# Eleven dense products as seven half-size products each, and a norm taken by halves of the tokens, in a fused inference layer on one core

## The chip, the cores and the metric

One of the eight cores of a Trainium2 chip runs the kernel; the other cores are idle. The metric is the device time of one execution in microseconds (us), the median of repeated runs. A core has TensorE (PE in the profile, its weight loads as PEld), VectorE (DVE), ScalarE (ACT), GpSimd (POOL), SyncE (SP) and 16 DMA engines.

## The reference, cut to what matters

The layer works on 1024 latent and 128 context tokens, T = 1152 in all, with 1024 channels. A first part (norm, input projections, a two-way recurrent scan in 16 heads, a short gated convolution) gives two arrays of 1152 x 1024, here x_a (the scan branch) and x_b (the convolution branch), and two gates. What follows is dense, all of it in float32, and it is this that the change touches:

```python
y_a = x_a @ w_pa
y_b = x_b @ w_pb
out = (gate_a * y_a + gate_b * y_b) @ w_o
x = x + gt1 * out
xn = rms_norm(x, norm2_g) * (1 + sc2) + sh2
x = x + gt2 * (square(relu(xn @ w_ff1)) @ w_ff2)     # w_ff1: 1024 x 4096, w_ff2: 4096 x 1024
y = rms_norm(x, final_norm_g)
```

Counted in products of 1152 x 1024 with 1024 x 1024, the dense part is eleven of them: pb, pa, wo, and four times f1 and f2.

## The kernel before, in words

Activations lie with channels on the partitions, as 8 tiles of 128 channels x 1152 tokens, and the tokens are taken in G = 3 groups of GN = 384 columns. A float32 operand is split in two parts of the rounded type fp32r, hi = round(x) and lo = x - hi, and a product is the sum of three matmuls: hi x hi, hi x lo, lo x hi.

**Weights.** SP loads blocks of 128 x 1024 (512 KB) into four ring slots. ACT's `high` (L1552, its copy at L1559) rounds a block to its hi part; POOL's `low` (L736, its subtraction at L739) makes the lo part, a tensor_tensor of 128x1024 whose two inputs and output lie in SBUF; SP loads the next block into the slot when the lo part is done (L639).

**PE.** `wave3` (L1210) takes one block: for each of the 3 token groups it waits for a free bank and issues 8 x 3 matmuls of 384 columns (4 x 3 for the second FFN product), each with its own weight load of 128 x 128. All matmuls of the dense part go through `mm` (L775). `first_wave` (L1227) and `first_hidden` (L1256) take the contraction tile by tile for the first block after a new input. Eleven products are 11 x 576 = 6336 matmuls. Six PSUM banks are used in rotation.

**VectorE.** The lo parts of the activations are SBUF to SBUF subtractions (L2042 for x_b and x_a, L2037 for the mixed branch, L2081 for the normalised input, L2095 for the hidden layer). Results come out of PSUM with one operand in PSUM: L2052 and L2056 with the gate, L2071 and L2117 with gain and residual, L2103 with the relu. L2105 squares in SBUF.

**The second norm** stands between wo and f1: squares on ACT (L1585), sums on VectorE, three matmuls with ones (each shown as two records, `gbank<-gts,ones` and `bank<-gts,ones`), square root on ACT, one reciprocal of 128x1152 (L2077), then eight tiles scaled (L2084), shifted (L1592), rounded (L1596) and split (L2081).

**The end.** The last e of the FFN is taken token group by token group; `final_tile` (L1279) transposes a tile of 128 tokens to token rows, `final_root` and `final_norm` (L1625, L2120) apply the last norm, and SP stores it. Tiles 6 to 8 come after the last matmul.

The order of work on each engine is written out by hand; each engine runs its own program in order and the semaphores tie them together. Ahead of the dense part, SP's list of the last scan steps holds a load of x_b per step that waits for the one before (L625, L626), loads of a bonus row (L594) and stores of x_a (L618, L635).

## Time and profile before

| | us |
|---|---|
| three runs | 2813.74, 2814.54, 2826.76 (median 2814.54) |
| the profiled execution: its span, from first to last instruction | 2809.6 |
| median of the runs less that span | 4.9 |
| busy in the span: PE, PEld, DVE, ACT, POOL | 2697.5, 2547.6, 1474.7, 844.6, 833.3 |
| dense part, first matmul to the end of the last | 1643.6 to 2792.6 |

The profiled execution has no time of its own beside its span. The span is read as three parts: prologue and projections up to about 1000 us, the scans up to 1643.6 us, the dense part and 17 us of output behind it. PE's busy time is that of a pipelined engine: what a matmul costs is read from the number of them in a stretch in which PE never waited.

### The profile page before, as it was taken

What the parts mean: (1) busy time and instruction counts of PE and PEld (TensorE: products, weight loads), DVE (VectorE), ACT (ScalarE), POOL (GpSimd) and SP (SyncE); (2) the same over time, 40 slices, a digit from 0 to 9 for tenths busy, and PEclk for the clock granted to TensorE, in tenths of its full rate; (3) what the DMA queues carried; (4) which work ended last, traced back from release to release, by engine and by line L of the source; (5) the groups of instructions that cost most, each with busy time, mean ns of one, the idle gap of its engine ahead of it and who ended that gap; (6) DMA issues with size and microseconds to landing.
All of it is one profiled execution on the core that took longest, in us unless ns stands there. A gap on an engine that the chain in (4) does not pass through costs nothing.

```text
span 2809.6 us, 65299 instructions
## 1 busy us (share of the span) xinstructions
PE 2697.5 (96%) x27766; PEld 2547.6 (91%) x27766; DVE 1474.7 (52%) x2774; ACT 844.6 (30%) x1547; POOL 833.3 (30%) x898
## 2 busy tenths in 40 slices
PE   4999999999999989999999989999799999999998
PEld 3899999999999977888888879998799999999997
DVE  4355585575664836876666642532633333333334
ACT  3434334244343323333333421111411111111113
POOL 1222233222222335555555522222122121121213
PEclk9999999999999989999999999999899999999999
DMA  7342533425425354445444552212111111111101
GB/s 311 102 141 72 180 88 125 144 83 161 138 69 180 90 176 127 142 133 147 134 135 136 155 203 80 88 56 75 34 45 38 45 38 44 45 37 45 45 31 68
DMA packets 276315, 293.86 MB, mean 105 GB/s; under 512 B 76128, under 2 KB 215776, under 8 KB 275936
## 3 DMA queue, kind: packets, MB, share of 16 engines
q1 hardware_dynamic: 268400, 259.26, 29.9%
q0 software_dynamic: 5904, 24.12, 2.3%
q10 hardware_dynamic: 1760, 6.82, 0.6%
q8 instruction: 196, 3.21, 0.5%
q14 instruction: 55, 0.45, 0.1%
HBM read 198.76 MB, written 91.36 MB: 103 GB/s over the span
## 4 chain that ended last, share of the span: by engine, by line
PE 93%; issue 2%; DVE 2%; DMA 1%; POOL 1%; ACT 1%; SPq 0%; DVEq 0%; POOLq 0%; ACTq 0%
PE gbank L775 26%; PE bank L775 24%; PE inv L775 23%; PE ser L775 17%; PE inv L977 1%; DMA ring<-in_wblocks 1%; PE bank L960 1%; DVE xr L1712 1%; DVE gmat L1885 0%; POOL wsp L739 0%; PE ser L1285 0%; DVE xb L2128 0%; SPq L454 0%; POOL xn_lo L665 0%; ACT xn_raw L1629 0%
## 5 line engine op out<-in xcount | busy, mean ns | idle before, releaser
L739 POOL TENSOR_TENSOR wsp<-ring,wsp 128x1024 fp32r<-128x1024 f32 x85 | 208.7, 2455 | 813.4 <-ACT wsp L1559 789.8
L659 POOL TENSOR_TENSOR wsp<-ring,wsp 128x1024 fp32r<-128x1024 f32 x67 | 205.1, 3061 | 666.3 <-ACT wsp L1347 666.3
L775 PE MATMUL gbank<-xn_hi,wsp 128*128 128x384 f32 x1312 | 348.9, 339 | 18.9 <-DVE xn_lo L2081 17.6
L775 PE MATMUL bank<-xn_hi,wsp 128*128 128x384 f32 x1312 | 346.6, 338 | 2.9 <-issue 2.5
L775 PE MATMUL inv<-xn_hi,wsp 128*128 128x384 f32 x1312 | 343.4, 337 | 0.8 <-issue 0.8
L775 PEld LDWEIGHTS gbank<-xn_hi,wsp 128*128 128x128 f32 x1312 | 240.7, 189 | 23.2 <-issue 16.0
L775 PEld LDWEIGHTS bank<-xn_hi,wsp 128*128 128x128 f32 x1312 | 239.8, 189 | 2.6 <-POOL wsp L739 0.7
L775 PEld LDWEIGHTS inv<-xn_hi,wsp 128*128 128x128 f32 x1312 | 238.1, 188 | 1.8 <-POOL wsp L659 1.1
L775 PE MATMUL ser<-xn_hi,wsp 128*128 128x384 f32 x816 | 218.5, 341 | 6.0 <-POOL xn_lo L665 6.0
L1559 ACT ACTIVATE wsp<-ring 128x1024 fp32r<-128x1024 f32 x85 | 89.5, 1053 | 443.6 <-PE inv L775 364.5
L775 PE MATMUL gbank<-xn_lo,wsp 128*128 128x384 f32 x656 | 221.9, 338 | 0.0
L775 PE MATMUL bank<-xn_lo,wsp 128*128 128x384 f32 x656 | 221.5, 338 | 0.0
L775 PE MATMUL inv<-xn_lo,wsp 128*128 128x384 f32 x656 | 220.5, 336 | 0.0
L1885 DVE TENSOR_TENSOR gmat<-gbank,gmask 128x1024 f32<-128x1024 f32 x144 | 175.6, 1220 | 49.5 <-PE gbank L775 48.7
L775 PE MATMUL gbank<-ub 64*64 64x128 f32 (+1 forms) x3456 | 182.4, 315 | 7.4 <-DVE gmat L1885 6.7
L775 PE MATMUL bank<-mix_lo,wsp 128*128 128x384 f32 x832 | 160.2, 335 | 1.0 <-POOL wsp L769 1.0
L775 PE MATMUL gbank<-mix_lo,wsp 128*128 128x384 f32 x832 | 160.8, 336 | 0.0
L775 PE MATMUL inv<-mix_lo,wsp 128*128 128x384 f32 x832 | 160.1, 335 | 0.0
L775 PEld LDWEIGHTS ser<-xn_hi,wsp 128*128 128x128 f32 x816 | 150.0, 189 | 8.9 <-POOL xn_lo L665 7.1
L1604 ACT ACTIVATE mix_lo<-gts 128x384 fp32r<-128x384 f32 x96 | 50.5, 526 | 323.2 <-DVE gts L2105 323.2
L775 PEld LDWEIGHTS bank<-mix_lo,wsp 128*128 128x128 f32 x832 | 145.6, 188 | 1.4 <-POOL wsp L769 1.4
L775 PEld LDWEIGHTS gbank<-mix_lo,wsp 128*128 128x128 f32 x832 | 146.0, 188 | 0.0
(397 smaller groups left out, 5504.9 us busy)
## 6 DMA issues: line engine op xcount, KB each, us to landing
ring<-in_wblocks SPq DMA_DIRECT2D x195, 512.0 KB, 4.1
ub<-op_d SPq DMA_DIRECT2D x144, 256.0 KB, 2.8
op_d<-ar SPq DMA_DIRECT2D x32, 576.0 KB, 5.4
op_d<-bk SPq DMA_DIRECT2D x32, 576.0 KB, 6.2
vb<-v_d SPq DMA_DIRECT2D x144, 64.0 KB, 3.1
xt_d<-xt_s POOLq DMA_DIRECT2D x8, 576.0 KB, 6.8
x_d<-zero SPq DMA_DIRECT2D x8, 576.0 KB, 6.8
v_d<-vn SPq DMA_DIRECT2D x8, 576.0 KB, 6.8
```

The source lines that it names most:

```text
L659: GT(wsp[s % 2][1][:], ring[(N_ADA_RING + s) % RING][:], wsp[s % 2][0][:].bitcast(F32), ALU.subtract).then_inc(S["wsplit_lo"], 1)
L739: nc.gpsimd.tensor_tensor(wsp[b % 2][1][:], ring[(N_MIX0 + b) % RING][:], wsp[b % 2][0][:].bitcast(F32), ALU.subtract).then_inc(S["wl_ok"], 1)
L775: return nc.tensor.matmul(out, lhsT, rhs, start=start, stop=stop)
L960: ins = nc.tensor.transpose(banks[3][:, y * P:(y + 1) * P], ub[v % LOADS][:, y // 2, 2 + y % 2, :], ident[:])
L977: ins = nc.tensor.transpose(inv[:, 0, x * P:(x + 1) * P], xt[:, place_of(v), :, :].rearrange("p h t -> p (h t)"), ident[:])
L1559: A(wsp[b % 2][0][:], ring[slot][:], ACT.Copy).then_inc(S["wh_ok"], 1)
L1604: A(hid_hi[:, s, cols(cg)], hsq[:, (G * s + cg) % 2, :], ACT.Copy).then_inc(S["hhi_ok"], 1)
L1712: ins = V.tensor_scalar(xr[:, c % 2, a:b], banks[1 + n % TURNS][:, a - cg * GN:b - cg * GN], mul1[:, c, kind:kind + 1], mods[:, c, kind:ki ...
L1885: V.tensor_tensor(gmat[v % SETS][:, d, :, :, :].rearrange("p h x t -> p h (x t)"), gbank[:, :, :], gmask[:, d:d + 1, :].to_broadcast([P, 2 ...
```

## The change

Each of the eleven products is cut in halves in all three directions: TH = 576 tokens, 512 output channels, 512 contraction channels. A quadrant of the activations is 4 tiles of 128x576, one of the weights is 4 tiles of 128 contraction channels x 512. In place of eight half-size products there are seven (Strassen's scheme in Winograd's form), in the order 2, 1, 6, 5, 3, 7, 4. Sums are carried in PSUM: ops 2, 1 and 7 start an accumulation, the others add onto the banks that the op before left. All eight banks are used, one per group; a group is 128 output channels x 288 tokens, 4 x 3 matmuls of 288 columns. So an op is 8 groups, 96 matmuls, and the dense part 77 ops, 7392 matmuls.

Per unit of seven ops, each engine then has:

- POOL: `w_low`, 4 per op, 28 in all, 128x512; `w_sum_out`, sums of weight quadrants, 4 each for ops 2, 6, 5, 7, 4, 20 in all, 128x512; `first_sums`, 4 sums of activations of 128x576 for op 3, put behind the last `w_low` of op 5. All read and write SBUF.
- VectorE: `a_parts`, sums of activation quadrants of 128x576 in SBUF (8 for op 6, 4 for op 5, 8 for op 3, 4 for op 7) and `a_low`, 4 per op, 128x576 in SBUF; reads of PSUM in pieces of 128x288 (`add_out`, `gated_out`, `gained_out`); `finish`, 4 per finished quadrant of 128x576 in SBUF: relu and square for f1 (quadrants 11, 22, 21), the gate for pb (11, 22, 21), gate and sum of the branches for pa (8 for 11, 22, 21; 4 for 12).
- ACT: `a_high` and `w_high`, 4 each per op, and `copy_out` for ops 2, 6, 5 of pb, pa and f1 and op 3 of f1.
- SP: one raw copy of each weight quadrant; the next unit's quadrant is loaded when the last sum or lo part that reads it is done.

In the order of the programs VectorE does `a_parts(q + 1)` and then the reads of op q. The sums for op q + 1 wait until PE has ended op q - 1, and the weights of group pair m of op q + 1 until PE has ended the same pair of op q.

The second norm is taken in two halves of the tokens while PE does ops of wo and the first of f1: squares, sums, six matmuls with ones to 96 rows, root, a reciprocal of 96x6, and a spread by six matmuls; then 8 scales of 128x576 for each half. The final tiles 0 to 3 go between the groups of the last op, tiles 4 to 8 behind it. Near the end of the scans SP loads three quadrants (3 MB) in one go in step 6 of the last pair, and the fourth earlier, in place of ring blocks.

```diff
+TH = T // 2
+GH = TH // 2
+KH = KT // 2
+HW = KH * P
+ORDER = (2, 1, 6, 5, 3, 7, 4)
+DENSE = ["pb", "pa", "wo"] + ["f1", "f2"] * 4
+PRODUCTS = len(ORDER) * len(DENSE)
+QUAD_OF = {2: "11", 1: "11", 6: "21", 5: "22", 3: "12", 7: "22", 4: "21"}
+OPENS = (2, 1, 7)
 ...
 @@ sync
+                if (p, j) == (PAIRS - 1, 6):
+                    sp.wait_ge(S["ada_full"], 4 * PAIRS)
+                    quads_in(0, "21")
+                    quads_in(0, "11")
+                    quads_in(0, "12")
 ...
 @@ gpsimd
+            def w_sum_out(n):
+                (q, m), s = divmod(n, KH), n % 4
+                u, op = product_of(q)
+                if op not in SUMMED_W:
+                    return
+                if op in (5, 7, 4) and q:
+                    pool.wait_ge(S["o_full"], 2 * KH * (q - 1) + 2 * m + 2)
 ...
+            def w_low(n):
+                pool.wait_ge(S["wh_ok"], n + 1)
+                GT(w_lo[n % 4][:], w_source(n), w_hi[n % 4][:].bitcast(F32), ALU.subtract).then_inc(S["wl_ok"], 1)
+            def first_sums(q):
 ...
+                pool.wait_ge(S["o_full"], 2 * KH * (q - 1))
+                pool.wait_ge(S["al_ok"], KH * (number(u, 1) + 1))
+                for k in range(KH):
+                    GT(a_sum[(KH * q + k) % (2 * KH)][:], plane(x, "11", k), plane(x, "12", k), ALU.add).then_inc(S["ap_ok"], 1)
+            w_sum_out(0)
+            for n in range(KH * PRODUCTS):
+                if n + 1 < KH * PRODUCTS:
+                    w_sum_out(n + 1)
+                w_low(n)
+                q, m = divmod(n, KH)
+                if m == KH - 1 and product_of(q)[1] == 5:
+                    first_sums(q + 1)
 ...
 @@ tensor
+            def group(q, g):
+                (m, th), n = divmod(g, 2), KH * q
+                op = product_of(q)[1]
+                if q:
+                    read_out(q - 1, g)
+                pe.wait_ge(S["wl_ok"], n + m + 1)
 ...
+                for k in range(KH):
+                    if g == 0:
+                        pe.wait_ge(S["al_ok"], n + k + 1)
+                    s = (n + k) % (2 * KH)
+                    chain(o, hi[:, k, :], a_hi[s][:, to], op in OPENS and k == 0, False)
+                    chain(o, hi[:, k, :], a_lo[s][:, to], False, False)
+                    ins = chain(o, lo[:, k, :], a_hi[s][:, to], False, k == KH - 1)
+                ins.then_inc(S["o_full"], 1)
 ...
 @@ vector
+            def a_parts(q):
+                u, op = product_of(q)
+                x = x_of[DENSE[u]]
+                if op in SUMMED_A and op != 3:
+                    dve.wait_ge(S["o_full"], 2 * KH * (q - 1))
 ...
+                    elif op == 3:
+                        dve.wait_ge(S["ap_ok"], KH * u + k + 1)
+                        ch.step(V.tensor_tensor(o, o, plane(x, "21", k), sub))
+                        steps[k] = ch.n
 ...
+                for k in steps:
+                    o = a_sum[(KH * q + k) % (2 * KH)][:]
+                    after(steps[k])
+                    V.tensor_tensor(o, o, plane(x, "11" if op == 6 else "22", k), sub).then_inc(S["as_ok"], 1)
+                for k in range(KH):
+                    a_low(q, k)
```

## Rows read from the trace of the kernel before

**Rows 1.** The page: span, busy time of each engine, chain of waits by engine.
```profile
span 2809.6 us, 65299 instructions
...
PE 2697.5 (96%) x27766; PEld 2547.6 (91%) x27766; DVE 1474.7 (52%) x2774; ACT 844.6 (30%) x1547; POOL 833.3 (30%) x898
...
PE 93%; issue 2%; DVE 2%; DMA 1%; POOL 1%; ACT 1%; SPq 0%; DVEq 0%; POOLq 0%; ACTq 0%
```

**Rows 2.** Windows: stretch, length, busy (instructions) PE, PEld, DVE, ACT, POOL, clock, DMA, GB/s.
```profile
1643.60:1945.00 301.40, 295.89 (x1663) 295.32 (x1664) 108.14 (x146) 53.71 (x66) 75.34 (x55) 0.99 0.30 105
1945.00:2000.00 55.00, 33.38 (x152) 29.36 (x151) 35.77 (x27) 27.98 (x32) 5.79 (x3) 0.81 0.07 20
2000.00:2740.00 740.00, 739.78 (x4267) 739.46 (x4265) 268.99 (x511) 110.16 (x156) 143.37 (x60) 1.00 0.13 42
```

**Rows 3.** Timeline of PE, first and last matmuls of the dense part: start, length.
```profile
1643.63 0.66 PE L775 MATMUL gbank<-xb_hi,wsp 128*128 128x384 f32 x1 [10.97 <-POOL wsp L739]
...
2788.16 4.40 PE L775 MATMUL inv<-mix_lo,wsp 128*128 128x384 f32 x24
2792.40 0.82 PE L1285 MATMUL ser<-ident,x 128*128 128x128 f32 x6
```

**Rows 4.** Timeline of PE in the scans: matmuls of 2 columns with full weight loads.
```profile
1222.46 1.05 PE L775 MATMUL bank<-sel,mrow 128*128 128x2 f32 x8
```

**Rows 5.** Groups of VectorE instructions by form in the dense part: busy, mean ns.
```profile
L2095 DVE TENSOR_TENSOR mix_lo<-gts,mix_lo 128x384 fp32r<-128x384 f32 x96 | 52.9, 551 | 1.0
L2117 DVE SCALAR_TENSOR_TENSOR x<-gbank,mods,x 128x384 f32<-128x384 f32 x56 | 34.5, 617 | 68.1 <-PE gbank L775 68.1
L2037 DVE TENSOR_TENSOR mix_lo<-mix_raw,mix_hi 128x384 fp32r<-128x384 f32 x24 | 26.6, 1109 | 28.2 <-ACT mix_hi L1579 28.1
L2117 DVE SCALAR_TENSOR_TENSOR x<-bank,mods,x 128x256 f32<-128x256 f32 x28 | 13.5, 484 | 40.9 <-PE bank L775 40.9
L2042 DVE TENSOR_TENSOR xa_lo<-xa,xa_hi 128x1152 fp32r<-128x1152 f32 x8 | 10.2, 1353 | 0.7 <-ACT xa_hi L1572 0.7
```

**Rows 6.** Groups of POOL and of ACT instructions by form.
```profile
L690 POOL TENSOR_TENSOR lm<-ltc,offm 128x128 f32<-128x128 f32 x144 | 59.3, 433 | 5.6
L769 POOL TENSOR_TENSOR wsp<-ring,wsp 128x1024 fp32r<-128x1024 f32 x11 | 26.4, 2397 | 32.2 <-ACT wsp L1623 32.2
...
L1559 ACT ACTIVATE wsp<-ring 128x1024 fp32r<-128x1024 f32 x84 | 88.4, 1053 | 437.6 <-PE inv L775 364.5 <-PE bank L775 73.1
L1604 ACT ACTIVATE mix_lo<-gts 128x384 fp32r<-128x384 f32 x96 | 50.5, 526 | 323.2 <-DVE gts L2105 323.2
```

**Rows 7.** Timeline of VectorE and POOL around one subtraction of the mixed branch.
```profile
1764.28 2.52 DVE L2037 TENSOR_TENSOR mix_lo<-mix_raw,mix_hi 128x384 fp32r<-128x384 f32 x1 [0.16 <-ACT mix_hi L1579]
...
1763.93 2.46 POOL L739 TENSOR_TENSOR wsp<-ring,wsp 128x1024 fp32r<-128x1024 f32 x1 [2.70 <-ACT wsp L1559]
```

**Rows 8.** The same two engines while x_a is split.
```profile
1754.57 3.89 DVE L2042 TENSOR_TENSOR xa_lo<-xa,xa_hi 128x1152 fp32r<-128x1152 f32 x3
...
1756.62 4.10 POOL L739 TENSOR_TENSOR wsp<-ring,wsp 128x1024 fp32r<-128x1024 f32 x1 [18.11 <-ACT wsp L1559]
```

**Rows 9.** The same two engines: a VectorE read of PSUM inside a POOL instruction.
```profile
2051.34 0.62 DVE L2117 SCALAR_TENSOR_TENSOR x<-gbank,mods,x 128x384 f32<-128x384 f32 x1 [1.34 <-PE gbank L775]
...
2050.39 2.41 POOL L739 TENSOR_TENSOR wsp<-ring,wsp 128x1024 fp32r<-128x1024 f32 x1 [8.50 <-ACT wsp L1559]
```

**Rows 10.** The same two engines in the scans: a SCALAR_TENSOR_TENSOR from SBUF.
```profile
1283.17 0.57 DVE L1970 SCALAR_TENSOR_TENSOR yf<-yf,pl,fbon 128x128 f32<-128x128 f32 x1
1283.78 0.35 DVE L1973 SCALAR_TENSOR_TENSOR yf<-yf,pl,bank 128x128 f32<-128x128 f32 x1
...
1282.77 0.82 POOL L710 TENSOR_TENSOR tt<-xt,ttm 64x128 f32<-64x128 f32 x2
```

**Rows 11.** Timeline, SP's loads of x_b; then a window, columns as in rows 2.
```profile
1619.57 0.43 SPq L626 DMA_DIRECT2D xb<-xb_d  x1
...
1624.77 0.43 SPq L626 DMA_DIRECT2D xb<-xb_d  x1
...
1660.00:1680.00 20.00, 20.00 (x116) 20.00 (x115) 2.32 (x5) 1.13 (x2) 5.81 (x4) 1.00 0.77 299
```

**Rows 12.** Timeline of PE: one transposed tile at the end.
```profile
2792.40 1.03 PE L1285 MATMUL ser<-ident,x 128*128 128x128 f32 x8
```

More of the change, by code:

```diff
@@ L179, with product_of, number, groups @@
 TAIL = [(PAIRS - 1, FIN_ORDER[i], NC * (PAIRS - 1) + i) for i in range(4, NC)]
+def product_of(q):
+    u, i = divmod(q, len(ORDER))
+    return u, ORDER[i]
+def number(u, op):
+    return len(ORDER) * u + ORDER.index(op)
+def groups(q):
+    return LAST_GROUPS if q == PRODUCTS - 1 else range(2 * KH)
+def filled_at(q, g):
+    return 2 * KH * q + list(groups(q)).index(g) + 1
+def reader(q):
+    u, op = product_of(q)
+    if DENSE[u] in ("wo", "f2"):
+        return "D"
+    if op in (2, 6, 5):
+        return "A"
+    return "A" if op == 3 and DENSE[u] == "f1" else "D"
+class Reads:
+    def __init__(self):
+        self.at, done = {}, {"A": 0, "D": 0}
+        for q in range(PRODUCTS):
+            e = reader(q)
+            for g in groups(q):
+                done[e] += 1
+                self.at[q, g] = (e, done[e])
+RD = Reads()
+SUMMED_A = {6: 0, 5: 1, 3: 2, 7: 3}
+SUMMED_W = {2: 0, 6: 1, 5: 2, 7: 3, 4: 4}
+def a_sums(q, k):
+    u, op = product_of(q)
+    return KH * (len(SUMMED_A) * u + SUMMED_A[op]) + k + 1
+def w_sums(q, m):
+    u, op = product_of(q)
+    return KH * (len(SUMMED_W) * u + SUMMED_W[op]) + m + 1
+class Finals:
+    def __init__(self):
+        self.at, n = {}, 0
+        for u, kind in enumerate(DENSE):
+            for quad in {"pb": ("11", "22", "21"), "pa": ("11", "12", "22", "21"), "f1": ("11", "22", "21")}.get(kind, ()):
+                for m in range(KH):
+                    n += 1
+                    self.at[u, quad, m] = n
+FN = Finals()
+F1_UNITS = [u for u, kind in enumerate(DENSE) if kind == "f1"]
 class Chain:
@@ L635, in _ @@
                 sp.dma_start(xa_d[q, :, c * C:(c + 1) * C], yf[q % 2][:, c * C:(c + 1) * C]).then_inc(S[f"xa_out{q % 2}"], 16)
[L636 to L639 removed]
+            for q in range(2):
+                sp.wait_ge(S[f"xa_out{q}"], 16 * UNITS // 2)
@@ L1625, in final_root @@
+            for q in range(PRODUCTS - 1):
+                period(q)
             def final_root(t):
@@ L2110, in _, with after @@
[L2110 to L2118 removed]
+            def after(n):
+                dve.wait_ge(S["dve_chain"], n)
@@ new lines, in read_out @@
+            def read_out(q, some=range(2 * KH)):
+                u, op = product_of(q)
+                kind = DENSE[u]
+                if kind in ("wo", "f2"):
+                    for g in some:
+                        gained_out(q, g)
+                elif reader(q) == "D":
+                    for g in some:
+                        if op == 3:
+                            gated_out(q, g)
+                        else:
+                            add_out(q, g)
+                        if g % 2 and g > 1:
+                            finish(q, g // 2 - 1)
+                    finish(q, KH - 1)
```

818 lines of the change are left out of this document (459 added, 359 removed).

## The prediction

> **What bounds the kernel now.** I read the page first: TensorE is busy for 96% of the span and makes up 93% of the chain that ended last [rows 1]. That is no proof for each stage, so I went to the windows of the part that the change touches. From 2000 to 2740 us PE did not wait at all: 740.0 us hold 4267 matmuls of 384 columns, 173.4 ns each, at the full clock of 2.4 GHz (1.00), while VectorE was busy 36% and POOL 19% of the time [rows 2]. The second norm is the one large hole: of the 55 us from 1945 to 2000 PE worked 33.4, at a mean clock of 0.81 [rows 2]. The dense part goes from 1643.6 to 2792.6 [rows 3], 1149.0 us; its 6336 matmuls at 173.4 ns are 1098.7, so 50 us are waits, cold matmuls, norm and tiles. Nothing ahead of 1600 us is touched and only SP's list right after it. So the question is: do seven products in place of eight shorten PE's work, and can the other engines feed it at the new pace?
>
> **PE's own work.** It removes 6336 matmuls and adds 7392 of 288 columns. 384 columns at 2.4 GHz are 160 ns, so the measured 173.4 holds 13.4 over the columns. The trace has no stream of 288. If the 13.4 is a cost per matmul, one of 288 takes 133.4 ns; if it is in proportion, 130.1. I take 133.4, since each matmul keeps its own weight load: an op of 96 is 12.81 us, a unit of seven 89.7, all eleven units 986.1 (961.7 by the other). The weight load does not forbid it: eight matmuls of 2 columns, each with a full 128x128 load, take 1.05 us [rows 4], at most 131 ns with the tail of the last in it.
>
> The Trainium skill, TensorE: Matmul & The Clock Gate, Back-to-back issue gap, gives columns / 2.4 + 2.5 ns: 162.5 for 384, where the row has 173.4, and 122.5 for 288. The sum below would by it be some 12 us lower: PE sets the pace only in stretch B of wo and f2, which would fall from 51.2 to 48.2 five times, and the slack of 3 that the norm uses would go.
>
> **What feeds PE.** This is where I see the cost. A VectorE subtraction of 128x384 with both inputs in SBUF began 0.35 us after a POOL subtraction and took 2.52 us [rows 7], where the same form takes 0.551 alone [rows 5]; it ended 0.41 us after POOL (its 384 elements at 0.96 a ns are 0.40). The mean over the 24 of that line is 1.109, twice the time alone [rows 5]. The other order: POOL began at 1756.62 while VectorE was at x_a, which ended at 1758.46, and POOL ended at 1760.72, 2.26 us later [rows 8], against 2.40 alone [rows 6]. But a VectorE instruction with one operand in PSUM is not touched: 0.62 us inside POOL's 2.41 [rows 9], against 0.617 in the mean [rows 5]. A SCALAR_TENSOR_TENSOR with its inputs in SBUF is: it began in POOL's 0.82, ended 0.15 after it and took 0.57, where the next one, of the same size with one input in PSUM, took 0.35 [rows 10]. So VectorE work with two SBUF inputs and POOL work exclude each other; their times add. The kernel before has little of either. The new one lives on both.
>
> The Trainium skill, SBUF — State Buffer, Who interferes with whom, has this rule and it speaks against the change: such a VectorE instruction and a GpSimd one that reads SBUF block each other for a whole instruction, whichever began first. The rows agree; without the rule and the rows PE's 12.81 us per op would stand for everything, which is rival 1.
>
> **Prices.** POOL 128x512: between 1.13 (half of the 2.26 behind VectorE [rows 8]) and 1.28 (between 0.433 for 128 and 2.397 for 1024 columns [rows 6]); I take 1.18, nearer the first, because most of them will queue behind VectorE. The 128x576 ones 1.33 (1.27 to 1.44). VectorE 128x576 in SBUF: from 0.551 for 384 and 1.353 for 1152 [rows 5] 0.75 alone; three in a row of 1152 take 3.89 [rows 8], a step of 1.27, 0.08 under one alone, so 0.67 in a row; behind POOL 0.41 + 192 / 0.96 = 0.61. I take 0.64. Reads of 128x288 from PSUM (about 0.52, between those of 256 and 384 columns [rows 5], less 0.08 in a row) can run while POOL works and are costed at nothing: 56 x 0.44 is 25 us of a unit in which VectorE's SBUF work is 33. If they come late, a bank is used again only 7 groups, 11.2 us, later.
>
> **A unit, by what must be ready.** Sums for the next op can't start before the op before the present one has ended, so nothing is done far ahead. I count in two stretches.
>
> A, while PE runs ops 1, 6, 5 (38.4 us) and until op 3 can start: POOL has the last lo part of op 1, 8 for op 6, 8 for op 5, then the 4 first sums, and one lo part of op 3: 18 x 1.18 + 4 x 1.33 = 26.6. VectorE has 12 + 8 + 12: 32 x 0.64 = 20.5. Together 47.0 against 38.4: PE stands 8.6 us, most of it ahead of op 3, whose sums stand behind `first_sums`.
>
> B, ops 3, 7, 4 and the next 2 (51.2 us): POOL 30 x 1.18 = 35.4, VectorE 20 x 0.64 = 12.8, together 48.2: PE sets it.
>
> So wo and each f2 take 47.0 + 51.2 = 98.2. f1 and pb have `finish`: 4 more in A, 49.6, 8 more in B, 53.3: 102.9. pa has 8 in A, 52.1, and 20 in B, 61.0: 113.1. Sum: 5 x 98.2 + 5 x 102.9 + 113.1 = 1118.6.
>
> **The norm.** 14 sums and 16 scales on VectorE in SBUF, 30 x 0.64 = 19.2, less the 3.0 that B leaves in wo: 16.2. The hole of 21.6 us [rows 2] goes, and with it the cold clock; the two halves stand for a few us for root and spread, which lie in the same backlog.
>
> **Start, end, DMA.** POOL makes two weight sums before the first lo part, 3 x 1.18 for one of 2.4: +1.5 with its wait behind VectorE. SP issues 3 MB in one go ahead of the x_b loads, each of which waits for the one before [rows 11]; at 299 GB/s [rows 11] that is 10 us in a queue with steps of 5.2 us, and bonus rows and x_a stores stand behind it: +3 (0 to 8). The last op has four tiles among its groups, 4 x 1.03 [rows 12] = 4.1; five tiles behind it against three, but VectorE and ACT had begun, so the 17 us of the end stay. Weights are 4 MB a unit, 47 GB/s, loaded in time except perhaps at pb to pa, where gates share the queue: nothing, 5 us if late. ACT's 56 roundings a unit at 0.63 to 0.68 [rows 6] and up to 32 reads at about 0.45 are 51 us of 90: covered. All in all 1118.6 + 16.2 + 1.5 + 3 + 4.1 = 1143.4, 5.6 less than 1149.0. The profiled span of 2809.6 becomes 2804.0; the median of the runs stands 4.9 above the span, so I forecast **2809 us**.
>
> With the low prices (1.13, 1.27, 0.615; 0 for SP) the sum is 1103, 2769 us; with the high ones (1.28, 1.44, 0.67; 8) 1215, 2880 us. About 0.5% (14 us) is what a measurement can tell from no change.
>
> **The rivals.**
> 1. *The two engines share well and PE sets everything.* 986.1 + some 15 (norm matmuls 6, start 4.5, tiles 4.1) = 1001: 2666 us. For: POOL and VectorE together did 36 + 19% without harm to PE [rows 2]; against: the exclusion is in every row of its kind that I looked at, and 52 POOL and 52 VectorE instructions per unit are 95 us at my prices. Chance 0.13.
> 2. *The exclusion costs more* (slower). The place is POOL's list around op 5: w sums, lo parts, then four first sums in order, with VectorE waiting for these and op 3 behind it. The price is POOL's 128x512. Each 0.01 us more is 4.2 us in the kernel (22 POOL instructions in 5 units, 52 in 6). From 1.19 on the change is no gain, from 1.23 it is a loss over 0.5%; at 1.28 it gives 2880. For: alone they take 1.28; waits between engines only add. Against: POOL's start overlaps VectorE's end [rows 8]. Chance 0.31.
> 3. *It costs less*: 1.13 to 1.17, 2769 to 2800 us, if hand-overs leave nothing idle. 0.28.
> 4. *A matmul of 288 columns takes as long as one of 384*, because what makes the 13.4 ns is the weight side: 7392 x 173.4 = 1282, + 15: 2962 us. Against: the loads' own pace [rows 4]. 0.03.
> 5. My forecast, within 0.5% either way: 0.25.
>
> Cases 2, 3 and 5 are one mechanism, 0.84 of the chance, with 2769 to 2880 as its range. To hold 8 in 10, the range reaches toward rival 1: 2710 to 2880. Faster by over 0.5%: 0.13 + 0.28 = 0.41; within: 0.25; slower: 0.31 + 0.03 = 0.34.
>
> **What would show it.** In the profile after: PE's pace in an undisturbed stretch, 96 matmuls in 12.8 us (12.5 or 16.6 by the others); PE idle before ops 3 released by `a_low` of VectorE, 5 to 9 us a unit; VectorE's 128x576 in SBUF with means well above 0.75 and POOL's 128x512 above 1.28, since each holds its wait; the unit of f2 near 98 us, of f1 near 103, of pa 113; no hole at the norm. It is wrong if PE's waits in the dense part add up to under 50 us, or if what PE waits for is a DMA.

## The result, and the profile after

The changed kernel takes **2870.15 us** (median of four runs, 2867.09 to 2874.10), the kernel before 2820.65 on the same chip (four runs, 2813.74 to 2830.64): 1.018 times as long, 95% interval 1.015 to 1.021. It is slower by 1.8%, where 2809 and "faster" as the likeliest sign were forecast; the time lies inside the range of 2710 to 2880.

The page of the changed kernel, in the parts that [rows 1] show of before:

```profile
span 2865.3 us, 68940 instructions
...
PE 2614.3 (91%) x28864; PEld 2460.4 (86%) x28864; DVE 2023.9 (71%) x3272; ACT 1101.6 (38%) x2132; POOL 1508.7 (53%) x1341
...
PE 68%; DVE 14%; POOL 8%; ACT 3%; issue 3%; DMA 2%; SPq 1%; DVEq 0%; ACTq 0%; POOLq 0%
```

PE's share of the chain went from 93% to 68%, and VectorE and POOL now hold 22% of it. The windows, with the columns of [rows 2]: the dense part, one `f2` unit, the `f1` unit ahead of it, then the first `f1` and `wo`, between which the norm lies.

```profile
1645.48:2848.29 1202.81, 1042.09 (x7474) 1034.16 (x7475) 976.76 (x1218) 465.37 (x861) 923.32 (x569) 0.93 0.15 52
2325.67:2428.24 102.57, 93.55 (x674) 92.88 (x673) 91.97 (x131) 34.45 (x56) 85.60 (x55) 0.95 0.13 42
2219.89:2325.67 105.78, 91.86 (x675) 91.45 (x673) 76.81 (x83) 46.37 (x92) 81.38 (x51) 0.94 0.12 41
1989.21:2117.23 128.02, 100.88 (x697) 99.90 (x697) 96.87 (x110) 61.39 (x119) 86.43 (x53) 0.87 0.10 34
1870.53:1989.21 118.68, 100.43 (x697) 98.97 (x697) 99.25 (x141) 41.49 (x69) 77.32 (x48) 0.91 0.14 46
```

The dense part takes 1202.8 us against 1149.0 before [rows 3]. In an ordinary unit (an `f1` or `f2` away from the norm and from the end) VectorE and POOL together show 158 to 178 us of busy time in 103 to 106: each one's durations hold its waits for the other. What PE waited for in this part (line, time in all, times, longest):

```profile
PE gbank L1411 <- POOL w_lo L946: 109.6, 14, 12.7
PE gbank L1411 <- DVE r L2363: 20.4, 10, 2.6
PE ser L970 <- DVE r L2390: 19.3, 2, 10.3
PE gbank L1411 <- ACT r L1763: 12.2, 5, 2.8
PE gbank L1411 <- DVE r L2307: 8.4, 1, 8.4
```

The fourth of these lines names the wrong engine. It is PE's wait ahead of op 5 in pb and in the `f1` units. In one of the latter ScalarE had copied out the bank that PE wants 4.7 us before PE went on at 2260.95; what ended 0.1 us before PE's start is POOL's lo part:

```profile
2259.53 1.32 POOL L946 TENSOR_TENSOR w_lo<-w_sum,w_hi 128x512 fp32r<-128x512 f32 x1 [3.10 <-ACT w_hi L1753]
```

The second line is what it says: ten waits, among them those ahead of ops 1 and 5 of each `f2` unit, end when VectorE has read a bank that PE wants to use again. This read stands in VectorE's program behind the next op's lo parts. Ahead of op 5 of an `f2` unit:

```profile
2362.54 7.16 DVE L2271 TENSOR_TENSOR a_lo<-a_sum,a_hi 128x576 fp32r<-128x576 f32 x4
2369.63 1.05 DVE L2363 SCALAR_TENSOR_TENSOR r<-gbank,mods,r 128x288 f32<-128x288 f32 x3
```
```profile
2370.19 0.40 PE L1411 MATMUL gbank<-a_hi,w_hi 128*128 128x288 f32 x1 [2.15 <-DVE r L2363]
```

PE's own pace is as forecast: where nothing holds it, 96 matmuls of 288 columns take 12.7 us, 132.3 ns each. From the starts of the first matmuls of each op, an `f2` unit is 15.1, 14.4, 15.0, 17.6, 15.1, 12.7, 12.7 us in the order 2, 1, 6, 5, 3, 7, 4, and an `f1` unit 12.7, 12.7, 15.6, 24.1, 15.1, 12.7, 12.7. The time between op 5's start and op 3's is where PE stands most: 88.4 us in 11 stalls ahead of op 3 and 31.4 in 11 ahead of op 5, of some 175 in all.

Groups of VectorE (L2271 to L2363) and POOL by form, busy and mean ns of one, from 1645 to 2840 us:

```profile
L2271 DVE TENSOR_TENSOR a_lo<-r,a_hi 128x576 fp32r<-128x576 f32 x128 | 200.8, 1626 | 69.5 <-ACT a_hi L1734 69.5
...
L2291 DVE TENSOR_TENSOR a_sum<-a_sum,r 128x576 f32<-128x576 f32 x44 | 71.7, 1688 | 53.9 <-POOL a_sum L955 53.9
...
L2298 DVE TENSOR_TENSOR a_sum<-a_sum,r 128x576 f32<-128x576 f32 x88 | 60.5, 745 | 0.0
...
L2307 DVE TENSOR_TENSOR r<-inv,r 128x288 f32<-128x288 f32 x36 | 14.6, 443 | 0.0
...
L946 POOL TENSOR_TENSOR w_lo<-raw_w,w_hi 128x512 fp32r<-128x512 f32 x132 | 231.9, 1773 | 113.3 <-ACT w_hi L1753 113.3
...
L931 POOL TENSOR_TENSOR w_sum<-raw_w 128x512 f32<-128x512 f32 x88 | 146.3, 1663 | 38.3 <-PE gbank L1411 30.4 <-PE inv L1411 3.0 <-PE ser L1411 3.0
...
L955 POOL TENSOR_TENSOR a_sum<-r 128x576 f32<-128x576 f32 x44 | 69.6, 1614 | 0.0
```

The same addition of 128x576 takes 0.745 us where POOL has nothing to do and 1.688 where it has; the read that has one operand in PSUM stays at 0.443. The timeline of the two engines while PE does op 6 of an `f2` unit shows how it comes about (start, length):

```profile
2355.80 6.82 DVE L2288 TENSOR_TENSOR a_sum<-r 128x576 f32<-128x576 f32 x4
...
2358.59 1.65 POOL L931 TENSOR_TENSOR w_sum<-raw_w 128x512 f32<-128x512 f32 x1 [0.15 <-PE gbank L1411]
2360.18 1.82 POOL L946 TENSOR_TENSOR w_lo<-zsum,w_hi 128x512 fp32r<-128x512 f32 x1
2361.96 1.83 POOL L931 TENSOR_TENSOR w_sum<-raw_w 128x512 f32<-128x512 f32 x1
```

POOL's ends lie at 2360.24, 2362.00 and 2363.79, 1.78 us apart, with one VectorE instruction between each two, although VectorE's own follow one another without a gap. At the forecast's prices a pair is 1.18 + 0.64 = 1.82. Where neither engine is held, a step of VectorE is 0.67 us and an instruction of POOL 1.28; 1.78 less 0.67 leaves 1.11 for POOL behind VectorE.

One thing had no term in the sum. Behind a stall PE does not come back at its own pace; the timeline of the first matmuls of an op 3:

```profile
2387.79 0.58 PE L1411 MATMUL gbank<-a_hi,w_hi 128*128 128x288 f32 x1 [4.62 <-POOL w_lo L946]
2388.17 0.44 PE L1411 MATMUL gbank<-a_lo,w_hi 128*128 128x288 f32 x1
2388.41 0.44 PE L1411 MATMUL gbank<-a_hi,w_lo 128*128 128x288 f32 x1
...
2392.86 0.29 PE L1411 MATMUL gbank<-a_hi,w_hi 128*128 128x288 f32 x1
2392.99 0.29 PE L1411 MATMUL gbank<-a_lo,w_hi 128*128 128x288 f32 x1
```

After 4.62 us without work the matmuls start 0.24 us apart, 288 columns at 1.2 GHz, and only after some twenty of them 0.13 apart. The dense part has 375 matmuls spaced at about 240 ns, 107 ns more than the others: 40 us. The mean granted clock of the part is 0.93.

### The profile page after: what moved, and what is told of

Its sections match the earlier page's. It is cut to its first block, busy times and chain, and to the rows that moved or that the text cites. A ratio compares the mean times of both kernels' runs of the same rounds, so it can differ in the third digit from the quotient of the medians.

```text
span 2865.3 us, 68940 instructions
## 1 busy us (share of the span) xinstructions
PE 2614.3 (91%) x28864; PEld 2460.4 (86%) x28864; DVE 2023.9 (71%) x3272; ACT 1101.6 (38%) x2132; POOL 1508.7 (53%) x1341
## 4 chain that ended last, share of the span: by engine, by line
PE 68%; DVE 14%; POOL 8%; ACT 3%; issue 3%; DMA 2%; SPq 1%; DVEq 0%; ACTq 0%; POOLq 0%
PE ser L970 17%; PE gbank L970 12%; PE bank L970 11%; PE inv L970 10%; PE gbank L1411 5%; POOL w_lo L946 5%; PE inv L1411 3%; PE ser L1411 3%; PE bank L1411 3%; DVE a_lo L2271 3%; POOL w_sum L931 3%; DVE a_sum L2291 3%; ACT a_hi L1734 2%; DVE a_sum L2288 2%; DVE r L2336 1%
## 5 line engine op out<-in xcount | busy, mean ns | idle before, releaser
L841 POOL TENSOR_TENSOR wsp<-ring,wsp 128x1024 fp32r<-128x1024 f32 x67 | 205.2, 3062 | 665.4 <-ACT wsp L1513 665.4
L1411 PE MATMUL gbank<-a_hi,w_hi 128*128 128x288 f32 x616 | 202.8, 329 | 151.2 <-POOL w_lo L946 109.6
L946 POOL TENSOR_TENSOR w_lo<-raw_w,w_hi 128x512 fp32r<-128x512 f32 x132 | 231.9, 1773 | 113.3 <-ACT w_hi L1753 113.3
L2271 DVE TENSOR_TENSOR a_lo<-r,a_hi 128x576 fp32r<-128x576 f32 x132 | 205.8, 1615 | 70.5 <-ACT a_hi L1734 70.5
L970 PE MATMUL ser<-xn_hi,wsp 128*128 128x384 f32 x816 | 217.3, 339 | 4.7 <-POOL xn_lo L847 4.7
L946 POOL TENSOR_TENSOR w_lo<-w_sum,w_hi 128x512 fp32r<-128x512 f32 x132 | 198.7, 1509 | 23.1 <-ACT w_hi L1753 22.5
L1411 PE MATMUL gbank<-a_lo,w_hi 128*128 128x288 f32 x616 | 198.6, 322 | 0.0
L1411 PE MATMUL gbank<-a_hi,w_lo 128*128 128x288 f32 x616 | 197.9, 321 | 0.0
L1411 PE MATMUL inv<-a_hi,w_hi 128*128 128x288 f32 x616 | 183.8, 298 | 0.0
L1411 PE MATMUL inv<-a_hi,w_lo 128*128 128x288 f32 x616 | 183.7, 298 | 0.0
L1411 PE MATMUL inv<-a_lo,w_hi 128*128 128x288 f32 x616 | 183.5, 298 | 0.0
```

The costliest lines, as they stand in the source:

```text
L841: GT(wsp[s % 2][1][:], ring[(N_ADA_RING + s) % RING][:], wsp[s % 2][0][:].bitcast(F32), ALU.subtract).then_inc(S["wsplit_lo"], 1)
L946: GT(w_lo[n % 4][:], w_source(n), w_hi[n % 4][:].bitcast(F32), ALU.subtract).then_inc(S["wl_ok"], 1)
L970: return nc.tensor.matmul(out, lhsT, rhs, start=start, stop=stop)
L1411: return nc.tensor.matmul(out, lhsT, rhs, start=start, stop=stop, skip_group_check=True)
L2271: V.tensor_tensor(a_lo[s][:], src, a_hi[s][:].bitcast(F32), sub).then_inc(S["al_ok"], 1)
```

## The experiments

What stands ahead of the dense part is the same in all, yet it ended between 1640 and 1652 us, so beside the time of a run I give the length of its **dense part**, from the first 288-column matmul to the end of the last: 1202.8 us in the changed kernel. "Beside" a time is the kernel before on the same chip. Numbers 1 to 11 have one timed execution each. Four executions of the changed kernel lie within 0.24% of one another, four of the kernel before within 0.6%; conclusions go by differences above that, or by the dense part and the lengths of units. Ordinary units of one kind repeat within 0.3 us in the trace of the changed kernel and within 0.6 in those of numbers 1 and 4 to 6; in the others they differ by up to 5 us.

**1. The weight sums left out.**

```diff
-                    out = w_sum[s][:].rearrange("p k c -> p (k c)")
-                    ins = GT(out, a[:, m, :], b[:, m, :], ALU.subtract)
+                    ins = GT(zsum[:, m, 0:1], a[:, m, 0:1], b[:, m, 0:1], ALU.subtract)
...
-                    src = w_sum[s][:]
+                    src = zsum[:, m, :].rearrange("p (k c) -> p k c", k=KH)
```

> Changed kernel, but POOL's 20 weight sums a unit shrink to one column each, and what they would have given is replaced by a constant (the weight sums are left out, so the products are of other weights; every rounding, lo part, sum of activations, matmul and read-out stays). Exclusion theory (VectorE work with two SBUF inputs and POOL work add up): stretch A of an f2 unit loses 8 x 1.18 us, from 47 to about 38.5, which is PE's own 38.4, B is PE-bound, so f2 units come to 90 to 93 us, f1 to 92 to 95, the kernel to about 2730 (2710 to 2760). Rival 'chain of hand-overs' (the time goes in semaphore steps first sums -> VectorE -> ACT -> VectorE -> POOL, and the weight sums lie beside it): waits before ops 5 and 3 stay at 8 and 3 us, the kernel above 2830.

Measured: 2773.43 us (2820.48 beside), dense part 1112.2. Its window, and VectorE's lo parts, whose number and size are untouched (1626 ns each in the changed kernel):

```profile
1641.75:2753.97 1112.22, 1026.05 (x7474) 1022.43 (x7475) 833.29 (x1218) 465.87 (x861) 629.15 (x569) 0.95 0.16 56
```
```profile
L2274 DVE TENSOR_TENSOR a_lo<-r,a_hi 128x576 fp32r<-128x576 f32 x126 | 121.4, 1019 | 60.0 <-ACT a_hi L1737 60.0
```

90.6 us go, and VectorE's busy time falls by 143 us (976.8 to 833.3) although none of its work was touched: that is the exclusion. The `f2` units are 95.3 to 95.8 us and the `f1` 98.7, above the 90 to 95 expected, and the kernel is 13 us above its range. The stalls ahead of op 5 go nearly whole (31.4 us become 1.6), those ahead of op 1 too (10.0 become 0.8), but 68.4 of the 88.4 us ahead of op 3 stay. So that wait has a cause of its own: all that op 3 needs (two late lo parts and four first sums on POOL, then twelve VectorE instructions) can begin only when op 6 has ended, and it does not fit into op 5's 12.7 us. From op 5's start to op 3's it took 17.4 us in `f2`, where it had taken 17.6 with the weight sums.

**2. The weight sums on VectorE.**

```diff
-            w_sum_out(0)
...
-                if n + 1 < KH * PRODUCTS:
-                    w_sum_out(n + 1)
...
+                    if g % 2 and q + 1 < PRODUCTS:
+                        w_sum_out(KH * (q + 1) + g // 2)
```

(`w_sum_out` itself is the same, with VectorE's add and subtract; it is called in VectorE's `read_out`.)

> Changed kernel, but the 20 weight sums a unit go from POOL to VectorE, each between VectorE's reads of the banks; same computation. VectorE gets MORE work (busy 71% before), POOL less. Exclusion theory: a 128x512 sum costs the shared resource 0.6 us on VectorE in place of 1.18 on POOL, so A falls by 8 x 0.58 = 4.6 and B by 7 us a unit: f2 near 96, f1 near 98, pa near 105, the kernel 2790 to 2815, and VectorE's mean durations fall although it does more. Rival 'VectorE is the engine that is late, its own load counts': 20 more instructions of 0.6 us make the units longer by some 5 us or more, the kernel above 2900.

Measured: 2839.07 us, dense part 1176.4, 26.4 less.

```profile
1644.26:2820.69 1176.43, 1040.31 (x7474) 1031.60 (x7475) 988.07 (x1437) 467.54 (x861) 571.23 (x350) 0.94 0.15 53
```

VectorE has 219 instructions more and its busy time is 11 us longer, while POOL's falls by 352 us. The rival is out: the time fell when VectorE got more to do. The gain is under half of the 55 to 80 us expected. The sums now stand between VectorE's reads and make these late: PE stands 20.2 us ahead of op 6, where it stood 4.2, and eight of these ten waits end with a read of a bank by VectorE.

**3. PE kept at work through the waits.**

```diff
+                if g == 0 and op in (5, 3):
+                    for k in range(KH):
+                        pe.wait_ge(S["al_ok"], n + k + 1)
+                        for _ in range(8):
+                            chain(banks[g][:, :GH], zr[:, 0:1].to_broadcast([P, P]), a_hi[(n + k) % (2 * KH)][:, 0:GH], False, False)
```

> Changed kernel, but ahead of group 0 of ops 5 and 3 PE runs 4 x 8 matmuls of 288 columns with zero weights into the bank (they add zero), eight after each lo part it waits for, so that it is not idle all through the wait; same result. If the 375 matmuls at about 240 ns in place of 133 (1.2 GHz after each stall), some 40 us, count in full: the kernel falls by 20 to 35 us, to 2835 to 2850, with first groups of op 3 at 1.6 us in place of 3.0. Rival: what stands behind a cold group would only wait for VectorE and POOL instead, so the kernel stays at 2865 or more, with longer waits elsewhere.

Measured: 2858.45 us, dense part 1197.3. The product's matmuls at 240 ns fall from 375 to 157 (the expectations of later runs say 169), which is 23 us, and each op 3 takes 12.7 us in place of 15.1. But the dense part is only 5.6 us shorter. (The runs' times differ by 11.7 us, but 3.8 of these lie ahead of the dense part, where nothing was changed, and 3 in the spread of the changed kernel's runs.) What the dense part lacks to the 23 us is filling that lies behind the last lo part, and PE's gain that meets the same VectorE and POOL work: `f1` units fall by 2.7 us, `f2` units rise by 2.5. So both theories hold a part; the slow clock costs 40 us as counted at PE, and I can show only a small part of it as time of the kernel.

**4. ScalarE's order.**

```diff
+                if product_of(q)[1] == 5:
+                    for k in range(3):
+                        copy_out(q, 2 * k)
+                        copy_out(q, 2 * k + 1)
+                        w_high(n + k)
+                    for k in range(KH):
+                        a_high(q + 1, k)
...
```

> Changed kernel, but ScalarE does the first three roundings of op 3's weights (each behind the two copies out of the banks it depends on) ahead of op 3's four activation roundings, not behind; same instructions in another order. If the order is what makes PE wait (POOL's first lo part of op 3 comes only after VectorE's whole part), the wait before op 3 falls by 3 to 5 us a unit and the kernel to 2820 to 2840. If POOL and VectorE are saturated together in stretch A, the lo part only changes its place in the queue: under 1 us a unit, the kernel at 2860 to 2875.

Measured: 2871.60 us, dense part 1204.9: nothing. By kind of unit it is two effects: `f2` units 2.6 us longer, `f1` units 2.6 shorter. In `f2` three lo parts of POOL now take turns with VectorE's last sums, where PE needs one for op 3's start; the two others, 2 x 1.1 to 1.2 us of the shared resource, answer to the 2.6. Why `f1` gains as much was not looked into. The order alone is not what makes PE wait.

**5. The first sums on VectorE.**

```diff
-                if m == KH - 1 and product_of(q)[1] == 5:
-                    first_sums(q + 1)
...
+                if op == 3:
+                    for k in range(KH):
+                        V.tensor_tensor(o, plane(x, "11", k), plane(x, "12", k), add).then_inc(S["ap_ok"], 1)
```

> Changed kernel, but the four first sums of op 3 are made by VectorE in place of POOL; same computation. In the changed kernel POOL and VectorE take turns there (a pair 1.9 us: POOL 1.3 and VectorE 0.6 of it). Exclusion theory: four sums cost 0.67 each on VectorE in place of 1.33 on POOL, 2.7 us less ahead of each op 3: 11 x 2.7 = 29 us, less 4 x 11 x 0.06 of start: the kernel at 2838 to 2848. Rival (VectorE is the late engine there, POOL helps it): 4 x 0.67 more on VectorE, nothing given back: 2870 to 2900.

Measured: 2832.77 us (2815.61 beside), dense part 1168.1: 34.7 less, 3.2 a unit, where 2.7 were expected, and 5 us below the range in time. A sum is cheaper on VectorE even where VectorE is what PE waits for.

**6. The norm's place in the orders.**

```diff
+                if q == 18:
+                    for i in range(KH, KT):
+                        norm_square(0, i)
                 if more:
                     w_high(n + 3)
...
+                if q == 19:
+                    norm_adds(0, range(KH, KT))
                 a_parts(q + 1)
...
-                    else:
-                        norm_scale(0, range(KH, KT))
                     read_out(q, range(KH, 2 * KH))
                     if q == 20:
                         norm_adds(1, range(1, KH))
+                        norm_scale(0, range(KH, KT))
```

> Changed kernel, but the norm's squares and sums stand earlier and its scales later in the orders of ScalarE and VectorE (squares of the first half ahead of the last weight rounding, sums ahead of the next op's activation sums, all reads of the op out of PSUM ahead of the four late scales); same computation. The units of wo and the first f1 cost 38 us above ordinary ones, of which PE stood 19.3 us for the norm's sums (VectorE), the rest at the spread, and at 1.2 GHz behind both. If the place in the two orders is what costs, 10 to 20 us go: the kernel at 2850 to 2860. If the norm's work itself (30 VectorE instructions of 0.64 us in a full unit) is what costs, under 4 us go.

Measured: 2869.94 us, dense part 1203.2: no gain. The `wo` unit is 2.9 us shorter and the first `f1` 3.1 longer: PE's wait for the first half's sums falls from 9.0 to 6.5 us, that for the second half's grows from 10.3 to 13.1. So these moves together do not help; whether another order would, or whether it is the norm's work in a full unit, is not settled.

**7. Op 3's sums made from op 6's.**

```diff
-                        dve.wait_ge(S["ap_ok"], KH * u + k + 1)
-                        ch.step(V.tensor_tensor(o, o, plane(x, "21", k), sub))
+                        t = (KH * q + k) % (2 * KH)
+                        ch.step(V.tensor_tensor(o, a_hi[t][:].bitcast(F32), a_lo[t][:].bitcast(F32), add))
...
+                        V.tensor_tensor(o, plane(x, "12", k), o, sub).then_inc(S["as_ok"], 1)
```

> Changed kernel, but op 3's activation sums are made from op 6's: x12 - (hi + lo of op 6), since x11 + x12 - x21 - x22 = x12 - (x21 + x22 - x11). POOL's four first sums a unit go, VectorE has as many instructions as before (two per sum). Exclusion theory: 4 x 1.33 = 5.3 us less ahead of each op 3, where PE stood 8.0 a unit: the kernel falls by 45 to 60 us, to 2810 to 2825. Rival (the chain of hand-overs VectorE, ScalarE, VectorE, POOL sets the wait, POOL's sums run beside it): 1 or 2 us a unit, the kernel above 2845.

Measured: 2800.12 us, dense part 1131.4, 71.4 less. The stalls ahead of op 3 fall from 88.4 to 14.5 us; those ahead of op 5 grow from 31.4 to 39.0. A unit is 6.5 us shorter for four POOL instructions less, more than their 5.3; behind a shorter stall there is less slow clock as well (250 matmuls at 240 ns for 375, 1.2 us a unit; mean granted clock 0.96 for 0.93). The kernel is 10 us below the range expected. Its dense part is 17.6 us shorter than that of the kernel before, too; its one time is 0.55% below the one beside it, which alone would be no proof.

**8. All of it together.** The weight sums on VectorE, the first of the next op's ahead of the lo parts; op 3's sums from op 6's; op 3's first weight rounding ahead of its activation roundings; the norm as in 6.

> All that the exclusion theory asks for together, same computation: weight sums on VectorE (the one of the next op's first weights ahead of the lo parts), op 3's sums from op 6's, op 3's first weight rounding ahead of its activation roundings on ScalarE, the norm's instructions in the better order. POOL keeps only the 28 lo parts of the weights a unit (34 us), VectorE has 72 instructions in SBUF of 0.6 to 0.67 (46 us) and its reads of PSUM (25 us, which run beside POOL). By the exclusion theory the shared part is 80 us a unit, under PE's 88.9, so only the waits ahead of op 5 and op 3 stay (dependence within one op): units of 92 to 97 us, the kernel at 2745 to 2790. By the rival (VectorE's own load, 71 of 92 us) no better than the weight sums on VectorE alone, 2839.

Measured: 2803.90 us, dense part 1134.4: above the range expected, and no better than number 7 alone. The `f2` units came to 95.7 us as they should, but `f1` units to 99.3, with 21.4 us in op 6. The timeline of POOL and of VectorE there, then PE's first matmul behind it:

```profile
2233.47 9.53 POOL L925 TENSOR_TENSOR w_lo<-w_sum,w_hi 128x512 fp32r<-128x512 f32 x1 [4.64 <-ACT w_hi L1727]
```
```profile
2231.97 2.76 DVE L2273 TENSOR_TENSOR a_lo<-a_sum,a_hi 128x576 fp32r<-128x576 f32 x4
2234.65 1.89 DVE L2259 TENSOR_TENSOR w_sum<-raw_w 128x512 f32<-128x512 f32 x3
2236.45 2.76 DVE L2293 TENSOR_TENSOR a_sum<-a_hi,a_lo 128x576 f32<-128x576 f32 x4
2239.13 2.76 DVE L2303 TENSOR_TENSOR a_sum<-r,a_sum 128x576 f32<-128x576 f32 x4
```
```profile
2243.11 0.58 PE L1385 MATMUL gbank<-a_hi,w_hi 128*128 128x288 f32 x1 [8.55 <-issue]
```

One POOL instruction stays open for 9.53 us. VectorE runs instructions with two SBUF inputs behind one another without a gap until 2241.89, and POOL ends 1.11 us after, its own time: it does not get in between two of them. (Four in 2.76 us at 0.75 each: each starts 0.08 us before the one before it has ended.) The Trainium skill, SBUF — State Buffer, Who interferes with whom, says that the one that started first holds the pair for its whole instruction while the other blocks; that leaves open who is next. In this row it is VectorE, a dozen times over. But it is not so always: in the timeline of the changed kernel above, POOL gets in between each two of VectorE's although these follow without a gap. Counted over the dense parts, POOL was never passed over where its instruction followed its own last one without a pause (182 cases with VectorE busy in that way in the changed kernel, 34 in this one). Where it came after a pause it was passed over in about half of the cases or fewer (27 of 51, 32 of 95). What decides between these is not known.

**9 and 10. Gaps in VectorE's bursts.** Three waits in `a_parts`, in the version of number 7 (with the one rounding earlier) and in that of number 8 (with the norm as in the changed kernel):

```diff
+                if q:
+                    dve.wait_ge(S["wl_ok"], KH * (q - 1) + 1)
                 steps = {}
...
+                if steps:
+                    dve.wait_ge(S["wl_ok"], KH * (q - 1) + 2)
...
+                    dve.wait_ge(S["wl_ok"], KH * (q - 1) + (3 if steps else 2))
                 for k in range(KH):
                     a_low(q, k)
```

> The version with op 3's sums made from op 6's (2800 us), with three waits added on VectorE inside each activation part: ahead of its sums, of its second sums and of its lo parts it waits until POOL's lo parts 0, 1 and 2 of the running op's weights are done; and op 3's first weight rounding ahead of its activation roundings on ScalarE. Same computation. Theory 'a burst starves POOL': a POOL instruction that stands behind VectorE instructions that follow one another without a gap gets in only after the last of them (2.5, 3.9 us in that version), so a gap where PE needs the lo part helps: 2775 to 2795. Rival (the two take turns fairly, the sum of the work counts alone): waits on VectorE only add idle time, 2805 to 2830.

> The version with all weight sums on VectorE and op 3's sums from op 6's (2804 us; there a POOL lo part stood 9.53 us, of which VectorE filled 8.5 with twelve instructions in a row, and PE stood 8.6 us ahead of op 5), with the norm in the changed kernel's order, plus the same three waits on VectorE in each activation part. Same computation. Theory 'a burst starves POOL': PE's 57 us ahead of ops 5 go to under 30, the 9.5 us POOL instructions to under 4, the kernel at 2755 to 2785. Rival (fair turns): the lo part is late because its rounding is late, the kernel at 2800 or more.

Measured: 2794.42 us (dense part 1123.5) and **2763.16 us** (1101.9), 2813.98 beside. Waits added to the busiest engine make the kernel shorter by 32.5 us of dense part in the second; 28 of these lie outside `wo` and the first `f1`, so the norm's other order is not what did it. PE's stalls ahead of op 5 go from 57.4 to 25.4 us. The same POOL instruction as above, in this version (4.19 us, where under 4 was expected), and the window of the whole part:

```profile
2209.32 4.19 POOL L925 TENSOR_TENSOR w_lo<-w_sum,w_hi 128x512 fp32r<-128x512 f32 x1 [4.64 <-ACT w_hi L1727]
```
```profile
1643.00:2745.00 1102.00, 1023.16 (x7475) 1015.69 (x7476) 983.87 (x1438) 468.98 (x863) 521.55 (x307) 0.96 0.16 58
```

In the first of the two the dense part is 8 us shorter and the time 5.7, at the edge of the 5 to 25 expected. There POOL's instruction came in between two of VectorE's in a row of its own 214 times, against 34 in number 8, so there was less to gain; how much of the 8 us is the waits' and how much the earlier rounding's was not separated.

**11. The same waits in the changed kernel alone.**

> Changed kernel, with only the three waits added on VectorE in each activation part (ahead of its sums, its second sums and its lo parts, until POOL's lo parts 0, 1 and 2 of the running op's weights are done); same computation. If POOL's starvation behind VectorE's bursts is a large part of what the changed kernel lost against the forecast: 2840 to 2860. If there the two take turns nearly everywhere (most VectorE instructions of stretch A take 1.8 us in its trace, so POOL already gets in between them) and the sum of the work is what counts: 2865 to 2880, and the waits before ops 5 and 3 stay at 31 and 88 us.

Measured: 2863.09 us (2815.97 beside), dense part 1194.5, 8.3 less: between the two ranges. The stalls ahead of op 3 fall from 88.4 to 65.8 us, and all of PE's idle time in the part by 17, but the matmuls at 240 ns grow from 375 to 455, which takes 8.6 of it back. Ordinary `f1` units are 3.0 us shorter in two cases of three, `f2` 0.6 in two of three (the third is 4 longer), `wo` 2.8 longer. So the bursts are a small part of the 61 us that the forecast missed.

**12 and 13. One more gap, and the filling again.** In VectorE's `read_out` a wait for the next op's lo part 0 ahead of its second weight sum; then that version with 4 x 4 filling matmuls, as in number 3.

```diff
+                    if g == KH - 1 and q + 1 < PRODUCTS:
+                        dve.wait_ge(S["wl_ok"], KH * (q + 1) + 1)
```

> The 2763 us version with one more wait on VectorE: within its reads of an op's banks, ahead of the second of the next op's weight sums, it waits for POOL's lo part 0 of that next op (in the first-feed-forward units three weight sums right behind four lo parts of the activations still kept POOL's instruction open for 4.19 us and PE 3 us ahead of op 5). Same computation. Theory 'a burst starves POOL': 2 to 3 us in each of six units, the kernel 2745 to 2757, 1.02 times as fast as the kernel before. Rival: the wait holds VectorE's own list by as much, 2760 to 2770.

> The version before it in this call, plus 4 x 4 matmuls with zero weights ahead of ops 5 and 3 on PE, behind each lo part it waits for; same result. Where they stood in the changed kernel (4 x 8), the matmuls at 240 ns fell from 375 to 169 and the time by 11.7 us. Here PE's waits are a third as long, so most of the filling comes on top: between 5 us less (the cold matmuls count) and 10 us more (22 x 4 matmuls of 133 ns behind the last lo part are 11.7 us).

Measured: 2766.64 us (2761.18 to 2769.03) and 2765.49 (2765.02 to 2768.48), 2809.01 beside; ratios to the kernel before 0.985 (0.983 to 0.988) and 0.985 (0.983 to 0.987). The dense parts are 1102.3 and 1105.3 us, for 1101.9 in number 10: neither adds to it what can be told from nothing, and the 2745 to 2757 expected of number 12 were missed, as its rival said. The wait moved PE's stalls: ahead of op 5 from 25.4 to 14.9 us, but 12.0 us are new at group 2 of op 3, for POOL's second lo part. As a change to the kernel before, the seven products with the assignment of numbers 12 and 13 are **1.5% faster**, where as first written they are 1.8% slower.

## Why the prediction was wrong

The direction was wrong. The exclusion of the two engines is there at about the price forecast; what failed is the sum made from it, in three places: work was added up over a stretch of three ops though it can be done only within one, the norm was priced by its instructions and not by the path through it, and two terms were put at nothing, the reads of the banks and the slow clock. Point by point:

- **PE's own work**: right. 12.7 us an op against 12.81. The Trainium skill, TensorE: Matmul & The Clock Gate, Back-to-back issue gap, has a formula for the gap of an isolated matmul that gives 122.5 ns for 288 columns; the stream here has 132.3.
- **The exclusion and its prices**: right. A pair takes 1.78 us for 1.82, and instructions with an operand in PSUM are not stretched. Ops 1, 6 and 5 of `f2` took 14.4 + 15.0 + 17.6 = 47.0 us, the forecast's stretch A to the tenth, but that is in part luck: it is 38.2 of PE's work, 7.1 of stalls (8.6 were forecast, most of it ahead of op 3, which got 4.8) and 1.7 of slow clock, which the forecast did not have. Experiments 1, 2, 5 and 7 show the mechanism, and rival 1 (PE sets everything) is out.
- **A unit, by what must be ready**: this step failed in part. For all its 0.84 of the chance on one mechanism, it added the shared work over three ops, as if a wait in one could be made good in the next. What op 3 needs can be done only in op 5's time. Experiment 1 shows it: with the weight sums gone the forecast's stretch A is no longer than PE's 38.4, and it measured 12.7 + 12.7 + 17.4 = 42.8. In `f2` the sum came out even, in `f1` stretch A is 12.7 + 15.6 + 24.1 = 52.4 for 49.6. And stretch B was put at 51.2 and 53.3, where it is 53.2 and 55.6: op 3 takes 15.1 us for 12.7, since its first twenty matmuls, more than a group, run at 1.2 GHz. Together the four ordinary `f2` units missed by 4.3 us each and the three ordinary `f1` by 2.8 (both with the wait that stands in `f2`'s first op): 26 us; pa missed by 5.1.
- **The reads of the banks**: this term was put at nothing, because they run beside POOL and a bank is wanted again only 7 groups later. They do run beside POOL (0.443 us whatever it does), but VectorE's program has them behind the next op's lo parts, and these take turns with POOL at 1.78 us each. So they came over 11.2 us late: 28.8 us of PE's idle time ends with such a read (L2363, L2307), 2.2 us ahead of op 1 and 2.1 ahead of op 5 in each `f2` unit. The last lo part ends only 0.4 us before the read, and no run moves the first read ahead of the lo parts, so what that would give is open.
- **The norm**: this is the term that was mis-sized most. `wo` and the first `f1` take 118.7 + 128.0 = 246.7 us, for 98.2 + 102.9 + 16.2 = 217.3: 29 us of the 59 by which the dense part missed. "The hole goes, and with it the cold clock" is wrong: PE stands 10.3 us for the norm's sums (L2390) in its longest wait of that kind, 19.3 in two, and the clock in the first `f1` is 0.87. The norm's work was priced as VectorE time added to a full unit; but PE's own order has the sums of squares in the middle of an op, and it stops there for the last of a chain through ScalarE and VectorE. In the second half VectorE is busy right up to it, so there the backlog counts. In the first half it is not: PE stood still from 1953.96 to 1962.97, and the chain ran through these lines, with VectorE idle for 6.35 us:

```profile
1951.52 2.39 ACT L1780 ACTIVATE r<-r 128x576 f32<-128x576 f32 x4
1953.82 2.38 ACT L1734 ACTIVATE a_hi<-r 128x576 fp32r<-128x576 f32 x4
```
```profile
1954.59 4.98 DVE L2271 TENSOR_TENSOR a_lo<-r,a_hi 128x576 fp32r<-128x576 f32 x4 [6.35 <-ACT a_hi L1734]
1959.49 3.33 DVE L2390 TENSOR_TENSOR r<-r 128x576 f32<-128x576 f32 x4
```

  The squares (L1780) stand behind the op's last weight rounding and the sums (L2390) behind the next op's lo parts. Experiment 6 moved both and gained 2.5 us of this wait, but lost as much in the second half; that the path sets the 29 us is read from the trace and not shown by a run.
- **The slow clock**: had no term, though the kernel before shows it at its hole (0.81, [rows 2]). With 8 us of stall a unit written down, matmuls at half pace behind each were to be expected. They are not in step with the wait: 4.6 and 11.2 us ahead of op 3 were both followed by 21 of them, 2.2 ahead of op 1 of `f2` by 15, and 2.8 ahead of op 5 of `f1` by one. 375 of them are 40 us at PE; how much of that is time of the kernel is open (experiment 3 took away 218 of them and the dense part fell by 5.6 us, with the filling in it).
- **Start, end, tiles**: right within 1 us: the first unit came to 106.9 against 102.9 + 1.5 + 3, the last to 3.5 over its kind for 4.1, the end to 17.0.
- **Rival 2**, "the exclusion costs more", gave the sign and the place (POOL's list around op 5 with op 3 behind it), but named as its price a POOL instruction above 1.19 us. POOL's instruction took 1.11 us behind VectorE and 1.28 alone, and the pair 1.78 for 1.82, so the price was not what was dearer; it is the order in which the work may be done that made the difference. "What would show it" had PE's waits ahead of op 3 at 5 to 9 us a unit: they are 8.0 in the mean, but 4.8 in `f2` and 11.3 in `f1`, so neither kind of ordinary unit lies in it. They show at POOL's lo part (L946), not at VectorE's `a_low`, since that lo part gets in only behind the last of them.

The dense part is 59 us over the sum: norm 29, ordinary units 26, pa 5, start and tiles 1 under. The slow clock lies inside these. The profiled execution's dense part began another 2 us late.

## What to carry to other kernels

Before work is given to POOL to relieve VectorE, look at where its operands are: an addition of two SBUF tiles costs the pair of engines twice as much on POOL (1.11 to 1.28 us for 128x512) as on VectorE (0.63, three in a row in 1.89), and VectorE's reads of PSUM are what POOL can run beside. Look also at what these reads stand behind in VectorE's own program. Sum such a shared resource per op, in the window in which its work may be done, and write a slow restart of PE behind every stall. A wait put into the busy engine, where the other has the instruction that PE needs, can shorten the kernel.

## What was not expected of the hardware

- A POOL instruction that comes after a pause, while VectorE runs instructions with two SBUF inputs without a gap, can be passed over by all that follow: 9.53 us open behind a dozen, 1.11 after the last of them. Where POOL's own instructions follow one another the two take turns at 1.78 us a pair, gap or no gap.
- Filling PE's waits with matmuls that add zero more than halves the slow ones (375 to 157), and the dense part is still only 5.6 us shorter.
- The part ahead of the change, the same in all kernels, ended between 1640 and 1652 us in the profiled executions.
